# Cutting the last token tile of a mixture-of-experts gather and scatter to its real rows

**Profiler page.** The page is one execution under the profiler, slowest core; times in us unless marked ns, Lnnn a source line. Parts: engine busy times, 40 slices in busy tenths (PEclk is TensorE's granted clock), DMA queues, the critical chain, the costliest instruction groups (busy, mean ns, idle before and its releaser), DMA issues.

```text
span 1369.6 us, 19516 instructions
## 1 busy us (share of the span) xinstructions
PE 1184.5 (86%) x7294; PEld 967.4 (71%) x7294; DVE 837.3 (61%) x1026; ACT 562.8 (41%) x683; POOL 24.6 (2%) x30
## 2 busy tenths in 40 slices
PE   4797879899999998999877778559779999999975
PEld 1594847788888887699644344128468888888874
DVE  1437376666566563755489998475766665665455
ACT  1333245555555551543332222023465555555321
POOL 2000001000000000000000000000010000000000
PEclk9899988999999999999865676569889999999998
DMA  9929550999999969653559999993139999999400
GB/s 330 386 105 368 186 184 14 356 333 337 333 341 330 344 211 374 231 179 130 178 203 335 346 353 342 360 332 124 62 106 355 333 334 341 333 340 331 164 3 32
DMA packets 143713, 355.40 MB, mean 259 GB/s; under 512 B 4706, under 2 KB 4899, under 8 KB 143652
## 3 DMA queue, kind: packets, MB, share of 16 engines
q1 hardware_dynamic: 142388, 350.98, 72.1%
q0 software_dynamic: 1264, 3.59, 0.8%
HBM read 351.28 MB, written 3.28 MB: 259 GB/s over the span
## 4 chain that ended last, share of the span: by engine, by line
PE 72%; DVE 18%; ACT 3%; SPq 2%; DMA 2%; issue 2%; ACTq 0%; DVEq 0%
PE gu L642 26%; PE pj L661 17%; PE pj L405 15%; DVE reg L1917 4%; DVE wring L1914 4%; PE gu L471 3%; PE tb L439 3%; PE gu L840 2%; PE tb L436 2%; PE gu L842 2%; DMA wring<-in_a_w_in 1%; PE pj L416 1%; PE pj L504 1%; SPq L945 1%; DVE yT L1925 1%
## 5 line engine op out<-in xcount | busy, mean ns | idle before, releaser
L1761 DVE TENSOR_TENSOR wlo<-wring,whi 128x2048 fp32r<-128x2048 f32 x128 | 290.1, 2289 | 102.2 <-ACT whi L1284 102.1
L1284 ACT ACTIVATE whi<-wring 128x2048 fp32r<-128x2048 f32 x128 | 244.7, 1916 | 143.0 <-PE gu L642 143.0
L661 PEld LDWEIGHTS pj<-tokB,wring 128*128 128x128 f32 x2048 | 233.4, 192 | 3.4 <-issue 0.7
L661 PE MATMUL pj<-tokB,wring 128*128 128x128 f32 x2048 | 234.0, 275 | 0.0
L642 PE MATMUL gu<-whi,xhi 128*128 128x512 f32 x512 | 207.3, 405 | 12.5 <-DVE xlo L1789 12.5
L642 PE MATMUL gu<-wlo,xhi 128*128 128x512 f32 x512 | 203.5, 398 | 0.0
L642 PE MATMUL gu<-whi,xlo 128*128 128x512 f32 x512 | 203.4, 397 | 0.0
L1173 ACT ACTIVATE reg<-pj 128x264 f32<-128x264 f32 (+2 forms) x148 | 73.3, 498 | 279.5 <-PE pj L661 145.1
L642 PEld LDWEIGHTS gu<-whi,xhi 128*128 128x128 f32 x512 | 97.8, 191 | 34.6 <-DVE xlo L1789 6.9
L642 PEld LDWEIGHTS gu<-whi,xlo 128*128 128x128 f32 x512 | 97.4, 190 | 23.2
L642 PEld LDWEIGHTS gu<-wlo,xhi 128*128 128x128 f32 x512 | 97.9, 191 | 21.6
(11 more groups left out here) (315 smaller groups left out, 1768.5 us busy)
## 6 DMA issues: line engine op xcount, KB each, us to landing
wring<-in_moe_w_gate SPq DMA_DIRECT2D x32, 2048.0 KB, 9.3
wring<-in_moe_w_up SPq DMA_DIRECT2D x32, 2048.0 KB, 10.0
wring<-in_moe_w_down SPq DMA_DIRECT2D x32, 2048.0 KB, 8.3
wring<-in_ada_w SPq DMA_DIRECT2D x24, 2048.0 KB, 14.0
wring<-in_cache_k SPq DMA_DIRECT2D x64, 512.0 KB, 5.1
wring<-in_cache_v SPq DMA_DIRECT2D x64, 512.0 KB, 5.1
wring<-in_a_w_in SPq DMA_DIRECT2D x4, 2048.0 KB, 19.9
wring<-in_a_w_out SPq DMA_DIRECT2D x2, 2048.0 KB, 17.2
```

The source lines that it names most:

```text
L661: m = pe.matmul(bank[:, i * P:(i + 1) * P], w[:, k, f * P:(f + 1) * P], aT[:, k, :], start=(k == 0), stop=(k == FB - 1))
L1284: act.activation(whi[q], quarter(wring, q, s), ACT.Copy).then_inc(hi_ready, 1)
L1761: dve.tensor_tensor(quarter(wlo, q, s), quarter(wring, q, s), whi[q].bitcast(F32), ALU.subtract).then_inc(lo_ready, 1)
```

**Timings so far.**

| what | value |
|---|---|
| median of 3 runs | 1371.32 us (1371.0 to 1376.31) |
| profiled execution, its own time | 1371.39 us |
| span of the trace | 1369.6 us |
| mean granted TensorE clock | 0.899 |
| TensorE matmuls busy | 1184.5 us (86%) |
| TensorE weight loads busy | 967.4 us (71%), beside the matmuls |
| VectorE busy | 837.3 us (61%) |
| ScalarE busy | 562.8 us (41%) |
| GpSimd busy | 24.6 us (2%) |

**Reference program.**

```python
def moe(h, router_w, router_bias, w_gate, w_up, w_down):
    ...
    wk = jnp.take_along_axis(scores, idx, axis=-1)
    wk = wk / wk.sum(-1, keepdims=True)
    gate = jnp.sum(jax.nn.one_hot(idx, N_EXPERTS, dtype=jnp.float32) * wk[..., None], axis=1)
    a = jax.nn.silu(jnp.einsum('td,edf->tef', t, w_gate)) * jnp.einsum('td,edf->tef', t, w_up)
    a = a * gate.astype(a.dtype)[..., None]
    return jnp.einsum('tef,efd->td', a, w_down).reshape(Bsz, T, D)
```

**Patch.** The 8-row tile of the gather is now read as 8 contraction rows, in place of 128 rows of which 120 had been filled with zeros; the zero fills on GpSimd, their semaphore and ScalarE's wait for it go. The low part of that tile (`gls`) moves to the start of the region `reg2`. The last tile of the scatter is transposed, copied, scaled and contracted over 16 rows in place of 128.

```diff
-        gls = rounded("sample_low", "reg2", 2 * C * T, D)
+        gls = rounded("sample_low", "reg2", 0, D)
...
+        def slots_of(k):
+            return P if k < NK - 1 else LAST
...
-        zeroed = sem("zeroed")
...
-                        group(P, T, [(x[:, c * P:(c + 1) * P], pickR[:, j, half * T:(half + 1) * T])
-                                     for j in range(3) for x in (gR[:, j, :], gl[:, j, :] if j < 2 else gls)])
+                        group(P, T, [(x[0:n, c * P:(c + 1) * P], pickR[0:n, j, half * T:(half + 1) * T])
+                                     for j, n in enumerate(tiles) for x in (gR[:, j, :], gl[:, j, :] if j < 2 else gls)])
...
-                    turned(P, yg[:, 4 * q:4 * q + 4, k * P:k * P + P])
+                    turned(slots_of(k), yg[:, 4 * q:4 * q + 4, k * P:k * P + slots_of(k)])
...
-                    group(P, T, [(x[:, cols], putR[:, k, :])
+                    group(P, T, [(x[0:slots_of(k), cols], putR[0:slots_of(k), k, :])
                                  for k in range(NK) for x in (yrR[:, k, :], row_low(k))])
...
-            def zero(l):
-
-                pool.wait_ge(tb_evac, at["turn0_9" if l == 0 else "rows7"])
-                pool.wait_ge(stored["cv" if l == 0 else "vs"], 16)
-                if l == 1:
-                    pool.wait_ge(pj_evac, at["b_out"])
-                pool.memset(gR[:, 2, :].bitcast(F32), 0.0)
-                pool.memset(gls.bitcast(F32), 0.0).then_inc(zeroed, 1)
-
...
-            zero(0)
...
-            zero(1)
...
-                act.wait_ge(zeroed, l + 1)
...
-                    n = P
+                    n = slots_of(k)
...
-                    rows, cols = P, slice(q * 512, (q + 1) * 512)
+                    rows, cols = slots_of(k), slice(q * 512, (q + 1) * 512)
```

**After the run.** Run time went up by 3.6%.

The changed kernel is slower: a median of 1425.2 us (1413.1 to 1431.5, 10 runs) against 1374.3 us for the kernel before (1371.0 to 1377.7, 10 runs), a ratio of 1.036, 95% interval 1.032 to 1.039. That is 50.9 us.

The account below looks back on a forecast made before the run. TensorE was taken as the bound in gather and scatter. Terms of 0 from the matmuls, 0 from the copies and about -0.1 us of waits gave 1371.2 us, range 1367.5 to 1376 us.

Parts of the forecast that it names:

- fewer contraction rows save nothing in a matmul: Gather and scatter: contraction rows are worked side by side on partitions, so cutting them from 128 gives no gain.
- the 96 matmuls cut to 8 or 16 rows: 64 matmuls of the gather and 32 of the scatter, cut from 128 contraction rows; priced at 0 us.
- The strongest rival: Gather and scatter: height changes break load/matmul overlap, 0.09 us for each of 96, 9 us later, 1380 us; no separate chance.
- the chance of an end slower by over 0.5%: Whole kernel: slower by over 0.5% 0.11, against within 0.5% 0.83 and faster by over 0.5% 0.06.
- the granted clock could move the end by a few microseconds either way: Clock shift, 0.66 in the stretch just ahead of the gather: a few microseconds either way; no separate chance.
- copies of 16 partitions cost as much as those of 128: Last tile's copies on ScalarE and VectorE, shortened from 128 to 16 partitions: 0 us gained.
- The transposes to 16 rows: Four transposes that now give 16 rows keep 128 streamed columns and were expected to run as the wide ones.
- the fills were off the path: Four GpSimd fills removed, 0.95 to 1.1 us each, with 9 and 25 us of slack before ScalarE needs them.

**Why the prediction was wrong.**

**The main cause.** The kernel is 50.9 us slower because TensorE no longer hides the weight load where the number of contraction rows goes from 128 to 8 or 16 and back: the load then starts 0.21 us after the matmul ahead of it, in place of together with it. Each group of the gather and the scatter (6 or 10 matmuls summed into one result) now has two such changes and takes 0.38 us longer at full clock, 18 us over the 48 groups. With these breaks the granted clock, once at half, also stayed there: in the profiled execution a gather took 30.7 us, where 12.4 and 13.3 us were enough before, and layer 1's scatter 21.6 us in place of 11.5. Half the clock is 30 of the 48.5 us that these four stretches lost. The changes of height were isolated in two ways. With the matmuls unchanged and only half the changes, every second group being summed in reverse order, the kernel took 1402.9 us in place of 1425.2. And with the kernel before left whole and one tiny 8-row matmul of 16 columns put into every gather group, it took 1392.2 us in place of 1375.6, and the gather of layer 1 again 31.2 us at half clock in its trace.

**That fewer contraction rows save nothing in a matmul: right.** Inside a run of matmuls of one height the short ones start 0.12 us apart at full clock, like the 128-row ones, and last about 280 ns against 284. The Trainium skill, TensorE: Matmul & The Clock Gate, section "Why this matters for your kernels", says the same of 32 rows: a single such matmul takes as long as one of 128. The trace agrees, for 8 and 16 rows.

**That the 96 matmuls cut to 8 or 16 rows therefore cost nothing: the step that failed.** The price was read from rows in which neighbours have the same height. What a matmul costs in a pipeline depends on its neighbour, too: two starts around each change are 0.21 to 0.23 us apart in place of 0.12. The trace of the kernel before already held this price, in layer 1's attention, where pairs of matmuls over 128 and over 64 rows alternate. Below them stands an unbroken run of the same form in layer 0 (both stretches at full clock; start and duration in us).

```profile
687.12 0.49 PE L842 MATMUL gu<-kst 128*128 128x128 f32 x2
687.54 0.49 PE L840 MATMUL gu<-reg 64*128 64x128 f32 x2
687.95 0.49 PE L842 MATMUL gu<-kst 128*128 128x128 f32 x2
...
524.76 3.62 PE L661 MATMUL pj<-tokB,wring 128*128 128x128 f32 x31
```

The four starts from 687.12 us on take 0.83 us; four in the unbroken run take 0.45 (31 matmuls, 0.11 us apart). The two changes again cost 0.38 us.

The same page of the Trainium skill, section "The mechanism", has a weight load pulled ahead of matmuls in flight where it goes to a row group that does not conflict with theirs, or to a background buffer, and lists an overlap of the two only where the row groups differ. Here loads overlap between neighbours of the same rows (starts 0.12 us apart with loads of 188 ns), and stop doing so between 128 and 8, 16 or 64 rows; the measurement decides. What holds the load back no run shows.

**The strongest rival was this mechanism, with its price too low.** A broken overlap of weight load and matmul was priced at half a load, 0.09 us, for each of 96 short matmuls: 9 us and an end at 1380 us. Measured are 0.38 us for a group with two short matmuls, 0.19 us each, 18 us in all: the way out of the short matmuls costs as much as the way in. The larger part, the clock, was not in the rival at all. And the chance of an end slower by over 0.5% was put at 0.11.

**That the granted clock could move the end by a few microseconds either way: wrong in size.** The prediction had a row with the clock at 0.66 in the 10 us ahead of the gather, and took no account of what brings it back. Before, it came back during dense 128-row matmuls: layer 1's gather began at half clock and had the full one within some 3 us. With the breaks it did not come back in 30 us. A gather with 128-row matmuls in its first half and a broken second half took 16.4 us in layer 1 and kept the full clock to its end: the breaks did not take the clock away there. In layer 1's scatter it fell 0.9 us after the start both before and after the change; before, it was back 3.4 us later, after the change not in 20.7 us. So in these traces the breaks kept the clock from coming back. With half the changes of height it came back in that scatter (13.0 us), but not in layer 1's gather (26.2 us). Where the gather of layer 0 began at full clock, with the gather's half of the change alone, it took 18.0 us. The changed kernel's times spread over 18 us, from 1413 to 1431, where those of the kernel before spread over 7; that fits a clock which is sometimes up at the first gather, a difference of 12.7 us, but only one execution of it was profiled, so this is not shown.

**That copies of 16 partitions cost as much as those of 128: right.** ScalarE's, mixed, took 662 to 697 ns (before, all over 128: 680 to 706) and VectorE's 729 to 752 ns (before: 742 to 751). The transposes to 16 rows, counted as four but in fact four groups of four, took a median of 273 ns mixed with the wide ones. **That the fills were off the path: right.** GpSimd is busy 3.8 us less and nothing is faster for it; in the trace of the kernel before they had ended 9 and 25 us before ScalarE wanted them. No run took the fills away alone, but with the fills kept and the tiny matmul added the gather of layer 1 was as slow as in the changed kernel.

**What stays open.** The gather's half alone loses 22.9 us and the scatter's 16.0, 38.9 together, 12 less than the whole; layer 0's gather began at full clock in the profiled run of the one and at half in that of the whole, which would be 12.7 us, but that is argued from single profiled runs. The 9.9 us outside the four stretches were not traced to a cause. Each clock reading comes from one profiled execution of its kernel. Of the heights between 16 and 96 rows only 64 is seen beside 128, in the kernel before, and there the break is present.

**What to carry to other kernels.**

Do not cut the contraction rows of an odd last tile inside an accumulation group of full tiles to save time: it saves none, and here each pair of changes between 128 and 8 or 16 rows cost 0.38 us at full clock. Keep such a tile filled with zeros to the full height (96 and 104 rows also cost nothing here), or, where short matmuls are needed, place them side by side, reversing every second group (1402.9 us in place of 1425.2 here). Before pricing a small break in a dense stretch, look at the clock in that stretch: if it is at half there and comes back, price also the case that with the breaks it does not. And look for the same sequence of forms elsewhere in the trace at hand: here it stood in layer 1's attention.

**What the runs showed of the hardware that was not expected.**

- The weight load goes unhidden at a change between 128 and 8 or 16 contraction rows (starts 0.21 to 0.23 us apart twice, in place of 0.12), and also between 128 and 64, but not between 128 and 96 or 104 rows. At half clock the two changes of a group cost 0.59 us.
- Dense matmuls over 8 rows alone, with no break at all for 21.4 us, did not bring the granted clock from half to full; over 96 rows it came back 6.6 us into the gather.
- 128-row matmuls with a break in every group (seven matmuls in 1.92 us) did not bring it up in 31 us either. Gathers with the same kind of breaks that were at full clock kept it, for 8.4 us in a half gather and 18 us in a whole one; layer 1's scatter, which lost it 0.9 us after its start with and without breaks, got it back only without them or with half of them.
